# A key and value panel moved between two query panels, and the head transposes spread with it

### What does this kernel compute?

```python
def swa_sink_mixer(h, positions, w_in, q_gain, k_gain, sinks, w_out):
    q, k, v, z = jnp.split(h @ w_in, np.cumsum([MIX_WIDTH, kvd, kvd]).tolist(), axis=-1)
    q = q_groups(rope(rms_norm(split_heads(q, N_HEADS), q_gain), positions), g)
    ...
    k = jnp.pad(kv_groups(rope(rms_norm(split_heads(k, g), k_gain), positions)), pad)
    v = jnp.pad(kv_groups(split_heads(v, g)), pad)
    ...
    o = merge_blocks(lax.map(block_fn, jnp.arange(s // Q_BLOCK)))
    return (o * jax.nn.silu(z)) @ w_out
```

### What does the change do?

The key and value panel goes between the two query panels, in the weights' order too. The second query panel is cut after three of its four slots, and the transposes of the first query half (both token halves) stand in the cut. The keys are transposed after the first z tile, the second query half after the second z tile, and the third z tile comes last. ScalarE, VectorE and GpSimd take their items in the new order: on VectorE the first half's `q_lo` stands ahead of the splits for the z tiles.

```diff
--- before.py
+++ after.py
@@ -114,8 +114,8 @@
         fm("a_z", a, 2608 + 256 * j)
     out_panels("a_out", w["a_w_out"])
     tm("b_q", b, 0)
-    tm("b_q", b, 512)
     add("b_kv", b.rearrange("(a p) n -> p a n", p=P)[:, :, 1024:1280], KT, 256, 2, "rows")
+    tm("b_q2", b, 512)
     for j in range(4):
         fm("b_z", b, 1280 + 256 * j)
     out_panels("b_out", w["b_w_out"])
@@ -423,9 +423,9 @@
                         last = meta_rows(o, lh, wh[:, j, :], wl[:, j, :], kt == k_first, kt == k_last)
                 return last
 
-            def tm_panel(name_s, xh_, xl_, banks, width=512, rows=2):
-
-                for q in range(KT // rows):
+            def tm_panel(name_s, xh_, xl_, banks, width=512, rows=2, first_q=0, last_q=None):
+
+                for q in range(first_q, KT // rows if last_q is None else last_q):
                     s = name_s + q
                     weights_ready(s)
                     for j in range(rows):
@@ -501,6 +501,9 @@
 
             def q_tiles(tt):
                 return [[qr[:, tt, P * k:P * k + P] for k in range(4 * half, 4 * half + 4)] for half in range(2)]
+
+            def q_half(tt, half):
+                return [[qr[:, tt, P * k:P * k + P] for k in range(4 * half, 4 * half + 4)]]
 
             def k_tiles(i, groups):
                 return [[kd[i][:, tt, g].rearrange("p u d -> p (u d)") for g in range(groups)] for tt in range(2)]
@@ -703,16 +706,23 @@
             out_projection(1, "ot_lo", 0, 1, first["a_out"], hx, (h_hi, h_lo))
 
             first_panel(1, first["b_q"], (0, 1))
-            tm_panel(first["b_q"] + 4, hx(h_hi), hx(h_lo), (2, 3))
+            tm_panel(first["b_kv"], hx(h_hi), hx(h_lo), (4, 5), width=256, rows=4)
+            tm_panel(first["b_q2"], hx(h_hi), hx(h_lo), (2, 3), last_q=3)
+            for tt in range(2):
+                pe.wait_ge(S["rp_out"], 9 + tt)
+                head_transposes(tt, 1, q_half(tt, 0))
+            tm_panel(first["b_q2"], hx(h_hi), hx(h_lo), (2, 3), first_q=3)
             pe.wait_ge(S["rp_free"], 12)
-            tm_panel(first["b_kv"], hx(h_hi), hx(h_lo), (4, 5), width=256, rows=4)
-            z_tiles(1, first["b_z"], 0, 2)
+            z_tiles(1, first["b_z"], 0, 1)
+            pe.wait_ge(S["rp_free"], 14)
+            pe.wait_ge(S["rp_act"], 14)
             pe.wait_ge(S["rp_out"], 12)
-            head_transposes(0, 1, q_tiles(0))
-            pe.wait_ge(S["rp_out"], 14)
-            head_transposes(2, 1, q_tiles(1))
+            head_transposes(2, 1, k_tiles(2, 2))
+            z_tiles(1, first["b_z"], 1, 2)
+            for tt in range(2):
+                pe.wait_ge(S["rp_out"], 13 + tt)
+                head_transposes(4 + tt, 1, q_half(tt, 1))
             z_tiles(1, first["b_z"], 2, 3)
-            head_transposes(4, 1, k_tiles(2, 2))
             pe.wait_ge(S["tq_dve"], 14)
             pe.wait_ge(S["m_n"], 1)
             for k in range(KT):
@@ -1130,23 +1140,31 @@
             attention(0, za)
             norm_stage(1, first["a_out"])
 
-            for i in range(4):
-                split_hi_to(first["b_q"] + 4 * (i // 2) + 4 + RING - 1 + i % 2)
-                head_item(first["b_q"] + 4 * (i // 2) + 4, i, 512, None, None, 0, 8 + i)
+            base = first["b_q"] + 4
             for i in range(2):
-                split_hi_to(first["b_kv"] + 2 + RING - 1 + i)
-                head_item(first["b_kv"] + 2, 4 + i, 128, vv[0][:, i, 0:128], ps[4 + i][:, 128:256], 0, 12 + i)
+                split_hi_to(base + RING - 1 + i)
+                head_item(base, i, 512, None, None, 0, 8 + i)
+            for i in range(2):
+                split_hi_to(base + 2 + RING - 1 + i)
+                head_item(base + 2, 4 + i, 128, vv[0][:, i, 0:128], ps[4 + i][:, 128:256], 0, 10 + i)
             act.wait_ge(S["ld_meta"], 16)
             A(ar[0:META, 4096:5120], meta_in, ACT.Square, accum_out=m_st[:, 0:1]).then_inc(S["m_sq"], 1)
-            split_hi_to(first["b_z"] + 5)
-            z_tanh(1, first["b_z"], 0)
-            z_tanh(1, first["b_z"], 1)
-            for i in range(4):
-                q_hi(i, 12, i // 2, i % 2)
-            split_hi_to(first["b_z"] + 6)
-            z_tanh(1, first["b_z"], 2)
+            split_hi_to(base + 5 + RING)
             for i in range(2):
-                key_hi(4 + i, 12, 0, i, 2)
+                q_hi(i, 12, i, 0)
+            base = first["b_z"]
+            for i in range(2):
+                split_hi_to(base + RING - 1 + i)
+                head_item(base, 2 + i, 512, None, None, 0, 12 + i)
+            z_tanh(1, base, 0)
+            for i in range(2):
+                key_hi(2 + i, 12, 0, i, 2)
+            split_hi_to(base + 1 + RING)
+            z_tanh(1, base, 1)
+            for i in range(2):
+                q_hi(4 + i, 12, i, 1)
+            split_hi_to(base + 2 + RING)
+            z_tanh(1, base, 2)
             attention(1, first["b_z"])
             split_hi_to(first["b_out"] + RING)
 
@@ -1639,25 +1657,33 @@
             attention(0, za)
             norm_stage(1, first["a_out"])
 
-            for i in range(4):
-                split_lo_to(first["b_q"] + 4 * (i // 2) + 4 + RING - 1 + i % 2)
-                rope_item(10 + i, 11 + i, i, 8, 4, i % 2, q8(i % 2, i // 2), 8 + i)
+            base = first["b_q"] + 4
             for i in range(2):
-                split_lo_to(first["b_kv"] + 2 + RING - 1 + i)
-                rope_item(14 + i, 15 + i, 4 + i, 2, 5, i, kd[2][:, i, 0:2], 12 + i)
+                split_lo_to(base + RING - 1 + i)
+                rope_item(10 + i, 11 + i, i, 8, 4, i, q8(i, 0), 8 + i)
+            for i in range(2):
+                split_lo_to(base + 2 + RING - 1 + i)
+                rope_item(12 + i, 13 + i, 4 + i, 2, 5, i, kd[2][:, i, 0:2], 10 + i)
             dve.wait_ge(S["m_sq"], 1)
             V.tensor_scalar(m_st[:, 1:2], m_st[:, 0:1], 1.0 / D, EPS, ALU.mult, ALU.add).then_inc(S["m_var"], 1)
-            split_lo_to(first["b_z"] + 5)
-            z_gate(1, 0)
-            z_gate(1, 1)
+            for i in range(2):
+                q_lo(i, 12, 8 + i, i, 0)
+            split_lo_to(base + 5 + RING)
+            base = first["b_z"]
             dve.wait_ge(S["m_rstd"], 1)
             V.tensor_scalar(meta_in, meta_in, m_st[:, 2:3], None, ALU.mult).then_inc(S["m_n"], 1)
-            for i in range(4):
-                q_lo(i, 12, 8 + i, i // 2, i % 2)
-            split_lo_to(first["b_z"] + 6)
+            for i in range(2):
+                split_lo_to(base + RING - 1 + i)
+                rope_item(14 + i, 15 + i, 2 + i, 8, 4, i, q8(i, 1), 12 + i)
+            z_gate(1, 0)
+            for i in range(2):
+                key_lo(2 + i, 10 + i, 0, i, 2)
+            split_lo_to(base + 1 + RING)
+            z_gate(1, 1)
+            for i in range(2):
+                q_lo(4 + i, 12, 12 + i, i, 1)
+            split_lo_to(base + 2 + RING)
             z_gate(1, 2)
-            for i in range(2):
-                key_lo(4 + i, 12 + i, 0, i, 2)
             dve.wait_ge(S["ld_misc"], 32)
             link(V.tensor_scalar(nsink, sink, -1.0, None, ALU.mult))
             attention(1, first["b_z"])
@@ -1938,8 +1964,9 @@
             norm_rstd(1, 0)
             norm_rstd(1, 1)
             for i in range(6):
-                head_rstd(8 + i, 8 if i < 4 else 2, q8(i % 2, i // 2) if i < 4 else kd[2][:, i % 2, 0:2])
-            rstd(m_st[:, 2:3], m_st[:, 1:2], "m_var", 1, "m_rstd")
+                if i == 4:
+                    rstd(m_st[:, 2:3], m_st[:, 1:2], "m_var", 1, "m_rstd")
+                head_rstd(8 + i, 2 if i in (2, 3) else 8, kd[2][:, i % 2, 0:2] if i in (2, 3) else q8(i % 2, i // 4))
             weigh(1)
             load_gain(2, io["norm_mix_g"], "pv", 36)
             norm_rstd(2, 0)
```

### Where does the old version spend its time?

How to read it: one execution, slowest core, us unless ns; L and a number is a source line. 1 busy time by engine, 2 the same in 40 slices (tenths; PEclk the granted TensorE clock), 3 DMA queues, 4 the chain that set the end, 5 groups by cost and what they waited for, 6 DMA issues and landing times.

```text
span 898.8 us, 13794 instructions
## 1 busy us (share of the span) xinstructions
PE 828.0 (92%) x5394; PEld 730.7 (81%) x5394; DVE 555.2 (62%) x948; ACT 425.1 (47%) x824; POOL 122.0 (14%) x130
## 2 busy tenths in 40 slices
PE   5989889998977899998899999999999899999997
PEld 4768787776877678998788868887998688999996
DVE  5898666646966745344645536776675664555555
ACT  4435637735444644434534524455343534444443
POOL 2335004511711300000010110021000100000000
PEclk9999889999969999999899999999999999999999
DMA  9746121033523135452342332322555365565551
GB/s 313 192 152 204 67 94 48 2 110 114 184 94 96 61 102 170 158 187 94 99 137 94 95 109 89 131 94 94 165 187 187 108 219 171 190 210 189 166 178 47
DMA packets 93504, 121.48 MB, mean 135 GB/s; under 512 B 8760, under 2 KB 69616, under 8 KB 93440
## 3 DMA queue, kind: packets, MB, share of 16 engines
q1 hardware_dynamic: 92432, 117.80, 40.5%
q0 software_dynamic: 432, 1.57, 0.5%
q10 hardware_dynamic: 576, 1.23, 0.4%
HBM read 119.55 MB, written 1.05 MB: 134 GB/s over the span
## 4 chain that ended last, share of the span: by engine, by line
PE 73%; DVE 14%; ACT 5%; issue 4%; POOL 1%; POOLq 0%; DVEq 0%; ACTq 0%
PE bank L406 20%; PE bank L408 19%; PE bank L407 19%; DVE w_lo L1301 4%; PE bank L534 2%; PE bank L581 2%; ACT w_hi L963 1%; PE bank L548 1%; PE bank L528 1%; ACT tmp L1061 1%; PE bank L835 1%; PE bank L413 1%; PE bank L412 1%; DVE small L1390 1%; DVE xres L1472 1%
## 5 line engine op out<-in xcount | busy, mean ns | idle before, releaser
L1301 DVE TENSOR_TENSOR w_lo<-raw,w_hi 128x1024 fp32r<-128x1024 f32 x216 | 268.0, 1247 | 162.0 <-ACT w_hi L963 159.9
L963 ACT CAST w_hi<-raw 128x1024 fp32r<-128x1024 f32 (+1 forms) x217 | 226.0, 1044 | 176.1 <-PE bank L408 167.2
L406 PE MATMUL bank<-h_hi,w_hi 128*128 128x256 f32 (+1 forms) x800 | 235.2, 294 | 7.6 <-DVE ar L1684 3.7
L407 PE MATMUL bank<-h_lo,w_hi 128*128 128x256 f32 (+1 forms) x800 | 231.4, 289 | 0.0
L408 PE MATMUL bank<-h_hi,w_lo 128*128 128x256 f32 (+1 forms) x800 | 230.4, 288 | 0.0
L406 PEld LDWEIGHTS bank<-h_hi,w_hi 128*128 128x128 f32 x800 | 155.9, 195 | 12.3 <-DVE ar L1684 4.0
L407 PEld LDWEIGHTS bank<-h_lo,w_hi 128*128 128x128 f32 x800 | 156.4, 195 | 0.3
L408 PEld LDWEIGHTS bank<-h_hi,w_lo 128*128 128x128 f32 x800 | 156.3, 195 | 0.0
L406 PE MATMUL bank<-w_hi,h_hi 128*128 128x512 f32 (+1 forms) x288 | 116.0, 403 | 12.8 <-DVE w_lo L1301 6.3
L408 PE MATMUL bank<-w_hi,h_lo 128*128 128x512 f32 (+1 forms) x288 | 113.5, 394 | 0.0
L407 PE MATMUL bank<-w_lo,h_hi 128*128 128x512 f32 (+1 forms) x288 | 113.4, 394 | 0.0
(11 more groups left out here) (313 smaller groups left out, 1240.6 us busy)
## 6 DMA issues: line engine op xcount, KB each, us to landing
raw<-in_w_in SPq DMA_DIRECT2D x24, 1024.0 KB, 5.2
raw<-in_a_w_in SPq DMA_DIRECT2D x14, 1024.0 KB, 5.2
raw<-in_w_ffn_gate SPq DMA_DIRECT2D x11, 1024.0 KB, 5.3
raw<-in_w_ffn_up SPq DMA_DIRECT2D x11, 1024.0 KB, 5.3
raw<-in_w_ffn_down SPq DMA_DIRECT2D x11, 1024.0 KB, 5.0
raw<-in_b_w_in SPq DMA_DIRECT2D x9, 1024.0 KB, 5.3
raw<-in_w_gate SPq DMA_DIRECT2D x8, 1024.0 KB, 5.3
raw<-in_a_w_out SPq DMA_DIRECT2D x4, 1024.0 KB, 5.0
```

The costliest lines, as they stand in the source:

```text
L406: mm(o, lh, rh, start=start, stop=False)
L407: mm(o, lh, rl, start=False, stop=False)
L963: nc.scalar.copy(split(w_hi, s), rawsub(s)[0]).then_inc(S["hi_ready"], 1)
L1301: V.tensor_tensor(split(w_lo, s), rawsub(s)[0], split(w_hi, s).bitcast(F), ALU.subtract).then_inc(S["lo_ready"], 1)
```

### How fast was the old version?

| what | value |
|---|---|
| time, median of 3 (lowest to highest) | 899.0 us (898.86 to 900.75) |
| the profiled execution, its own time | 900.66 us |
| its span | 898.8 us |
| TensorE busy | 828.0 us (92%) |
| VectorE busy | 555.2 us (62%) |
| ScalarE busy | 425.1 us (47%) |
| GpSimd busy | 122.0 us (14%) |
| chain of work that ended last | PE 73%, DVE 14%, ACT 5%, issue 4%, POOL 1% |

### Did it help?

The kernel needs nearly the same time, 0.36% less.

The changed kernel takes 896.57 us (median) against 899.83 us for the kernel before, timed in the same rounds; the ratio is 0.9964, with a 95% interval from 0.9953 to 0.9975. That is faster by about 3.3 us, 0.36%. One of the eight executions of the kernel before took 1022.87 us, far above the rest, and is left out of the ratio. The profiled execution took 896.66 us, its span 894.8 us. From the page: the span, TensorE's and the other engines' busy time, and the chain that ended last.

What follows compares the result with a forecast made beforehand. The prediction took VectorE to bound the kernel; a later attention start against clock given back summed to about +0.8 - 0.5 = +0.3 us, no change, so 899.3 us, with a range of 896.8 to 901.8 us.

Steps and rivals of the forecast that it cites:

- VectorE bounds the stage up to the attention: Before the second attention: VectorE works almost without a gap, while TensorE waits 4.0 us and 2.4 us.
- New waits: VectorE some 2 us for the transposes, TensorE about 2 us for the splits behind them: At the first half's low copies: VectorE waits some 2 us, and TensorE about 2 us for the first z tile's splits.
- The attention starts 0 to 1.5 us later: Start of second attention: VectorE's last copy ends about where it did, and the attention starts 0 to 1.5 us later.
- a split and a gate: VectorE's line ahead of the last copy: one split and one gate leave it, about 1.14 + 0.35 = 1.5 us.
- Full clock at the attention's start gives 1 to 2 us: The attention's first z tile and scores may run at full clock, not 0.50, giving back 1 to 2 us.
- about +0.8 - 0.5 = +0.3 us: Sum for the stage: +0.8 us and -0.5 us make +0.3 us, taken as no change.
- half clock did come over the third z tile: Strongest slower case: half clock through the third z tile into the attention, start 1.5 us late, another 1 us lost, 901.5 us.

### Why was the prediction wrong?

The prediction was 899.3 us, no change, in a range from 896.8 to 901.8 us; the kernel took 896.57 us, faster than the range.

The main cause of the gain is TensorE's clock at the start of the second attention. Before, TensorE waited 2.4 us there for VectorE's last copies, and then made the first scores and the first z tile of the attention at a granted clock of 0.50, that is 1.2 GHz: 9.03 us from its first matmul to the second row maximum (VectorE takes one row maximum for each of the attention's 12 jobs). After the change the third z tile fills that place, the clock is 1.00, and the same work takes 6.72 us. That it is the clock and not the new order was shown with the old order: 28 extra matmuls in that wait, whose results nobody uses, brought the section to 6.47 us, and the kernel was faster by 0.24% (0.09% to 0.40%). That it is the place of the third z tile was shown both ways: this part alone, put into the kernel before, gained 0.33% (0.16% to 0.49%), as much as the whole change; with this part undone in the changed kernel the half clock was back and the time was 900.45 us, 0.12% above the kernel before (from 0.01% under to 0.25% over it). The moved key and value panel and the cut query panel were not needed for the gain.

Point by point:

- *VectorE bounds the stage up to the attention.* Right for the kernel before, where TensorE waited 2.4 us for VectorE's last copy. After the change VectorE's line still leads there, but not by that copy: its last query rotation ends at 254.51 us, GpSimd scales that item (1.04 us), TensorE transposes it at 255.75 us and makes the third z tile, and it reaches the transposes of `meta` at 260.52 us without a wait, when the last copy has been done since 259.98 us. That copy ended 36.00 us after the start of the first query item's square (259.98 - 223.98) in place of 36.68 us (259.86 - 223.18); the attention's first matmul came 0.55 us sooner after the square.
- *New waits: VectorE some 2 us for the transposes, TensorE about 2 us for the splits behind them.* Right in kind; they measured 2.12 and 2.9 us. VectorE's 2.12 us count in its line, below; TensorE's 2.9 us cost nothing at the end, as the chain to the attention ran through VectorE's later items.
- *The attention starts 0 to 1.5 us later.* Wrong: it started 0.55 us earlier in this stage. The forecast set a wait of some 2 us against a split and a gate and left out the rest of VectorE's line: the three splits that stand one behind the other took 4.27 us before (231.28 to 235.55 us), as one of them lasted 2.07 us and the others 1.2, and take 3.42 us after (243.13 to 246.55 us); what held the long one is not shown. An idle time of 0.35 us went too. So 1.6 (split and gate) + 0.35 + 0.85 - 2.12 = 0.68 us came back on VectorE.
- *Full clock at the attention's start gives 1 to 2 us.* The mechanism was right and the size was not: it gave 2.31 us. The failing step is the sum, "about +0.8 - 0.5 = +0.3 us". It counted the clock at 0.5 us, a third of the middle of its 1 to 2 us, where 2.31 us came, and it added 0.8 us for a later start, where the start came 0.55 us earlier. With the measured sizes these two terms make -2.86 us. The half clock did come over the third z tile, as the prediction feared (0.57 at 257 to 259 us), but it ended before the attention.
- *What the prediction had not counted.* A second stretch of half clock, inside the attention, lay at 293 to 297 us before, where TensorE sets the pace, and at 279 to 283 us after, where it does not. The section from the sixth to the ninth row maximum took 7.60 us before and 6.07 us after, 1.53 us less. That the section is shorter at full clock is read from the rows; what moves the stretch is not shown, and it may differ between executions of one kernel. With extra matmuls in the waits of the kernel before it stayed late, and the section took 7.42 to 8.24 us. But all four traces with the late stretch, that of the kernel before among them, are of executions 0.6 to 2.5 us above the median of their kernel, and all four with the early one (6.07 to 6.09 us) of executions under the median or within 0.1 us of it. One of those four is the changed kernel with the third z tile put back, which was not faster. So how much of the 3.3 us this section gives is open.

Together these are 0.55 + 2.31 + 1.53 = 4.39 us, against 4.37 us between the same marks of the two traces (the last 0.02 us are lost in the other sections). The two traced executions, 900.66 and 896.66 us, differ by 4.00 us and the medians by 3.3 us. A single trace is one execution, and the changed kernel's times alone spread over some 3 us (894.96 to 898.25).

"Whether your matmuls stay warm is determined by your loop nest", says the Trainium skill in "TensorE: Matmul & The Clock Gate", section "Loop structure matters more than you think". This case agrees: the same matmuls in another order took 6.72 us, at a granted clock of 1.00, and not 9.03 us, begun at 0.50.

What stays open: when a wait halves the clock. In the changed kernel an added wait of 2.77 us ahead of the attention left it at 1.00 in the traced execution (three of that kernel's ten executions were some 4 us slower, and of those there is no trace). Before, 2.4 us did not leave it there, nor did 1.60 us with the wait filled in part, nor the changed kernel's own waits of 2.9 and 2.6 us ahead of the first z tile and of the last query transposes. In every trace with a half-clocked start of the attention a wait stood ahead; the reverse does not hold.

### What carries over to other kernels?

Look at what TensorE does just before a stretch that it bounds: a wait of 2.4 us there cost about as much again after its end, and 2.3 us came back without the attention starting more than 0.6 us earlier. Independent matmul work that has to be done anyway belongs into that wait, even where it could as well be done earlier; here it ran in part at half clock itself and the gain still came. The half clock was moved and not removed: what counts is that it does not fall where TensorE sets the pace. Before moving much, try the smallest reordering that does this: here one z tile put behind the key transposes gave what the whole change gave.

### What did the runs show of the hardware that was not expected?

An idle time did not always lower the clock: an added wait of 2.77 us ahead of the attention left it at 1.00 in one trace, while 1.60 us in another kernel was followed by 0.68 and 0.50. Half clock did not always cost time either: from the attention's second to its sixth row maximum the kernels took 21.06 to 21.09 us, with a stretch of it inside or without. And matmuls whose result nobody uses made a kernel faster, by 0.28% (0.17% to 0.38%) with 64 of them in the two waits.
